# Weight units of a two-branch attention layer: cast from float32 into their slots at the first two uses, stored in bfloat16 at the second

## Chip, cores and metric

One Trainium2 chip; the program runs on 8 cores, each on 20 blocks of 512 tokens of its own, with all weights. The metric is the device time of the slowest core in microseconds.

## What is computed

One encoder layer over ten sequences of 8192 tokens of width 1024 (eight prompt, two sample; 81920 tokens in all). Cut to what matters here:

```python
h = rms_norm(x, g_pre) * (1 + scale) + shift          # scale, shift, gate from c @ w_ada + b_ada
proj = einsum('bsd,de->bse', h, w_in)
qa, ka, va, za, qb, kb, vb, zb, ga, gb = split(proj)
oa = neighbourhood_attention(qa, ka, va, na_rpb) * silu(za)   # 8 heads of 64, window 8 x 16 on a 64-wide grid
ob = sliding_window_attention(qb, kb, vb, sink) * silu(zb)    # 8 query, 2 key heads, |t-s| <= 128
merged = sigmoid(ga) * (oa @ w_pa) + sigmoid(gb) * (ob @ w_pb)
return x + gate * rms_norm(merged @ w_out, g_post)
```

Weights come in float32; the kernel multiplies in bfloat16.

## The kernel before

Each core walks over 20 blocks k of 512 tokens. In a block TensorE alternates attention steps (`qk` and `pv` items) with *fills*, the dense products that write one of four PSUM banks `MM`: projections `QA`, `KA`, `VA`, `KB`, `VB`, `QB`, gates `Z` and `G`, the branch projections `P`, and the output `Y`. `work_order` writes this order out once; every engine walks the same list and handles its own part, and `s_fill` counts the fills that TensorE has finished.

The weights are cut into 17 units (`UNITS`): QA, KA, QB, VA, ZA, ZB, OUT0, OUT1 of 128 x 4096 elements (1 MB in bfloat16), KVB of 128 x 2048, and H0 to H7 of 128 x 3072 (a slice of both gates and both branch projections). Each unit is used once a block (KA, VA and KVB serve the block ahead), so there are 340 uses, in the list `units`. Use j has slot j mod 4 (`NW` = 4) of `wbuf` and may be loaded when use j - 4 has ended (`C.unit_end`). In the order of uses block 0 has the seven units named in `DIRECT` (uses 0 to 6), then QA, KA, VA, KVB, QB and ZA for the second time (7 to 12), then H0 to H7 for the first time (13 to 20), ZB for the second (21), QA, KA and VA for the third, OUT0 and OUT1 for the first (25, 26). H0 to H7 come for the second time as uses 30 to 37, OUT0 and OUT1 as 42 and 43.

Only POOL's DMA queue casts. Before the change:

- `load_direct` (L1086 to L1091) on POOL casts each of the seven `DIRECT` units from float32 straight into its slot at its first use; SP stores the slot in bfloat16 to `bf_*` in DRAM (L1163, L1164) as soon as the cast has landed (`d_wc`), and `d_cv` counts the store.
- The dictionary `casts` (L1099) has POOL cast H0 to H7, OUT0 and OUT1 from DRAM to DRAM (L1155), two units behind each of five items. All H casts are issued together in the run, since POOL passes these items without waiting there.
- Every other use is a plain load of `bf_*` by SP (`load_unit`, L1166 to L1171), which waits for the end of use j - 4, for the store out of that slot where it has one, and up to block 2 for `d_cv` of the unit itself.

SP's queue also carries the start loads, and between the third and fourth plain load the eight loads of `w_ada` for the gate (L1191), which two `gate` fills (L647) use ahead of H0. ScalarE's queue loads x for the norms (L741); POOL's also loads x for the residual (L1097, behind the mT addition L1130 of three of the eight H units) and writes y (L1149). The lines of VectorE and ScalarE are not touched by the change.

Of the kernel before, what the change touches and what calls it, by code (L numbers as in the profile page):

```python
# [14 lines left out]
UNITS = ["QA", "KA", "QB", "KVB", "VA", "ZA", "ZB"] + ["H%d" % f for f in range(8)] + ["OUT0", "OUT1"]  # L15
UI = {nm: i for i, nm in enumerate(UNITS)}
U_W = {nm: 256 if nm == "KVB" else 384 if nm[0] == "H" else 512 for nm in UNITS}
DIRECT = ("KA", "VA", "KVB", "QA", "QB", "ZA", "ZB")
NW = 4
# [285 lines left out]
def build(n_tb):  # L305
# [29 lines left out]
    def sem(name):  # L335
        return es.enter_context(nc.semaphore(name))
# [60 lines left out]
    d_cv = {nm: sem("d_cv_" + nm) for nm in UNITS}  # L397
    d_wc = {nm: sem("d_wc_" + nm) for nm in DIRECT}
    d_wb = [sem("d_wb%d" % s) for s in range(NW)]
# [21 lines left out]
    units = sorted(C.unit, key=C.unit.get)  # L421
    direct = [j for j, (nm, k) in enumerate(units) if nm in DIRECT and nm not in [u[0] for u in units[:j]]]
    n_direct = len(direct)
    assert direct == list(range(n_direct))

# [63 lines left out]
    def pe_prog(e):  # L489
# [6 lines left out]
        def unit_of_work(item):  # L496
            j = C.unit[unit_of(item)]
            if j < n_direct:
                e.wait_ge(d_wc[units[j][0]], 16)
            else:  # L500
                e.wait_ge(d_wb[j % NW], 16 * sum(i % NW == j % NW for i in range(n_direct, j + 1)))
            return weights(j % NW, units[j][0])
# [582 lines left out]
    def pool_prog(e):  # L1085
        def load_direct(j):  # L1086
            nm = units[j][0]
            if j >= NW:
                e.wait_ge(s_fill, C.unit_end[units[j - NW]])
                e.wait_ge(d_cv[units[j - NW][0]], 16)  # L1090
            e.dma_start(out=wbuf[:, j % NW, 0:8 * U_W[nm]], in_=w_unit[nm]).then_inc(d_wc[nm], 16)  # L1091

        def load_xr(i):
            if i < n_own:
                if i >= NXR:
                    e.wait_ge(d_y[i % NXR], 16 * (i // NXR))
                e.dma_start(out=xr[:, i % NXR, :], in_=xe[(i + 2) * 128:(i + 3) * 128, :]).then_inc(d_xr[i % NXR], 16)  # L1097

        casts = {("QA", 1, 0): ("H0", "H1"), ("KA", 2, 0): ("H2", "H3"), ("VA", 2, 0): ("H4", "H5"),  # L1099
                 ("KB", 2): ("H6", "H7"), ("QB", 1, 0): ("OUT0", "OUT1")}  # L1100
        after = {C.unit_end[units[j - NW]] - 1: j for j in range(NW, n_direct)}
        e.memset(small[:, SM_MH:SM_MH + 1], -0.5).then_inc(s_memset, 1)
# [3 lines left out]
        for item in order:  # L1106
# [45 lines left out]
            if C.fill.get(item) in after:  # L1152
                load_direct(after[C.fill[item]])
            for nm in casts.get(item, ()):
                e.dma_start(out=w_bf[nm], in_=w_unit[nm]).then_inc(d_cv[nm], 16)  # L1155
        for xi in range(NXR):
            e.wait_ge(d_y[xi], 16 * len(range(xi, n_own, NXR)))

    def sp_prog(e):
        def load_unit(j):  # L1160
            nm, k = units[j]
            if j < n_direct:
                e.wait_ge(d_wc[nm], 16)  # L1163
                e.dma_start(out=w_bf[nm], in_=wbuf[:, j % NW, 0:8 * U_W[nm]]).then_inc(d_cv[nm], 16)  # L1164
                return
            e.wait_ge(s_fill, C.unit_end[units[j - NW]])  # L1166
            if j - NW < n_direct:
                e.wait_ge(d_cv[units[j - NW][0]], 16)
            if k <= 2:
                e.wait_ge(d_cv[nm], 16)  # L1170
            e.dma_start(out=wbuf[:, j % NW, 0:8 * U_W[nm]], in_=w_bf[nm]).then_inc(d_wb[j % NW], 16)  # L1171

# [7 lines left out]
        for i in (0, 2, 1, 3):  # L1180
            e.dma_start(out=rp[i], in_=rpbx[:, i, :]).then_inc(d_rp, 16)
        for j in range(n_direct):
            load_unit(j)
        for j in range(n_direct, n_direct + 3):
            load_unit(j)
# [4 lines left out]
        for kc in range(8):  # L1190
            e.dma_start(out=gst[kc], in_=wada_r[:, kc, 2048:3072]).then_inc(d_gst, 16)  # L1191
        for j in range(n_direct + 3, len(units)):
            nm, k = units[j]
# [146 lines left out]
```

## Time and profile before

| | us |
|---|---|
| three runs | 2631.55, 2632.22, 2633.85 |
| median | 2632.22 |
| profiled execution, span of the slowest core | 2634.6 |
| spans of the 8 cores | 2624.9 to 2634.6 |
| TensorE busy | 2538.6 (96%) |
| VectorE, ScalarE, POOL busy | 1468.9, 1341.1, 440.4 |
| DMA | 469.71 MB, 178 GB/s in the mean |

The profiled execution has only its span listed, not a time of its own; the span is 2.4 us above the median. TensorE is the engine that sets the end: its idle time is 96 us, and most of it lies in the first 225 us. In the shares of DMA a cast counts by the bytes that it writes (bfloat16), and a queue's share is the time of its packets over 16 engines.

### The profile page before, as it was taken

How to read it: one execution, taken by the hardware profiler on the slowest of the kernel's cores; microseconds unless marked ns; L12 is line 12 of the kernel's file. 1: busy time of each engine (PE TensorE's matmuls, PEld its weight loads, DVE VectorE, ACT ScalarE, POOL GpSimd, SP SyncE). 2: the span in 40 equal slices, each digit the busy share in tenths (PEclk: the TensorE clock that was granted, in tenths of full speed). 3: DMA queues.
4: the chain of work that ended last, by engine and by line, in shares of the span. 5: the costliest groups of instructions: out<-in, count | busy, mean ns of one | idle time of the engine just before them, and what ended most of it. 6: DMA issues, size and time to landing. Idle time of an engine off the chain costs nothing.

```text
span 2634.6 us, 58077 instructions; the slowest of 8 cores (2624.9 to 2634.6 us)
## 1 busy us (share of the span) xinstructions
PE 2538.6 (96%) x19080; PEld 1349.5 (51%) x19080; DVE 1468.9 (56%) x2803; ACT 1341.1 (51%) x2176; POOL 440.4 (17%) x672
## 2 busy tenths in 40 slices
PE   5986999999999999999999999999999999999997
PEld 1442555554555644655645556545556455555443
DVE  1561555656555466665555657545456665555773
ACT  3452555555555555555555555555555555555442
POOL 1000211212121212121111212121212121111122
PEclk9997999999999999999999999999999999999999
DMA  9998545546464646454554546364645454544444
GB/s 262 228 162 173 196 173 172 178 161 208 141 220 139 230 141 205 156 189 153 200 170 168 192 153 202 138 229 138 216 152 194 156 189 160 193 171 151 166 163 144
DMA packets 89950, 469.71 MB, mean 178 GB/s; under 512 B 10216, under 2 KB 10216, under 8 KB 67072
## 3 DMA queue, kind: packets, MB, share of 16 engines
q1 hardware_dynamic: 53040, 322.84, 36.2%
q0 software_dynamic: 24528, 99.10, 13.9%
q10 hardware_dynamic: 12096, 44.05, 4.9%
q8 instruction: 168, 2.75, 0.4%
q14 instruction: 118, 0.97, 0.1%
HBM read 432.36 MB, written 57.18 MB: 186 GB/s over the span
## 4 chain that ended last, share of the span: by engine, by line
PE 92%; DMA 2%; issue 1%; ACT 1%; DVE 1%; another core or an unknown queue 1%; POOL 0%; DVEq 0%; SPq 0%; ACTq 0%; POOLq 0%
PE MM L524 29%; PE MM L529 13%; PE MM L685 11%; PE MM L695 9%; PE MM L514 7%; PE MM L507 6%; PE S L570 3%; PE OB L605 3%; PE S L577 3%; PE OB L616 2%; PE MM L540 1%; PE MM L550 1%; PE MM L668 1%; DMA xr<-xe 1%
## 5 line engine op out<-in xcount | busy, mean ns | idle before, releaser
L524 PE MATMUL MM<-hT,wbuf 128*128 128x512 bf16 x3584 | 847.9, 380 | 2.3 <-ACT hT L770 1.8
L817 ACT ACTIVATE PT<-S 128x1024 bf16<-128x1024 f32 (+1 forms) x560 | 540.4, 965 | 285.9 <-PE S L577 157.1
L795 ACT ACTIVATE th<-MM 128x512 f32<-128x512 f32 x480 | 289.6, 603 | 487.8 <-PE MM L524 336.1
L524 PEld LDWEIGHTS MM<-hT,wbuf 128*128 128x128 bf16 x3584 | 323.1, 98 | 371.9 <-issue 44.4
L529 PE MATMUL MM<-hT,wbuf 128*128 128x256 bf16 x3072 | 367.3, 273 | 2.1 <-ACT hT L770 2.1
L529 PEld LDWEIGHTS MM<-hT,wbuf 128*128 128x128 bf16 x3072 | 288.4, 98 | 54.0 <-issue 19.2
L1130 POOL TENSOR_TENSOR mT<-m 128x512 bf16<-128x512 f32 x160 | 203.2, 1270 | 655.9 <-DVE m L1028 613.5
L685 PE MATMUL MM<-oT,wbuf 128*128 128x512 bf16 x1280 | 311.1, 381 | 1.0 <-DVE oT L1065 1.0
L854 DVE TENSOR_TENSOR PT<-PT,TS 128x1024 bf16<-128x1024 bf16 x230 | 165.4, 719 | 247.4 <-ACT PT L817 246.7
L695 PE MATMUL MM<-wbuf,mT 128*128 128x512 bf16 x1280 | 302.1, 380 | 0.8 <-POOL mT L1130 0.8
L1028 DVE SCALAR_TENSOR_TENSOR m<-th,MM 128x512 f32<-128x512 f32 x320 | 214.1, 685 | 105.4 <-PE MM L685 102.1
L514 PE MATMUL MM<-hT,wbuf 128*128 128x512 bf16 x840 | 201.8, 385 | 35.1 <-DMA wbuf<-bf_KVB 27.8
L878 DVE TENSOR_TENSOR PT<-PT,TN 128x768 bf16<-128x768 bf16 (+1 forms) x160 | 112.5, 703 | 217.9 <-ACT PT L817 217.5
L695 PEld LDWEIGHTS MM<-wbuf,mT 128*128 128x128 bf16 x1280 | 114.6, 98 | 133.9 <-issue 18.5
L805 ACT ACTIVATE ysq<-MM 128x512 bf16<-128x512 f32 x160 | 95.7, 598 | 168.2 <-PE MM L695 166.1
L685 PEld LDWEIGHTS MM<-oT,wbuf 128*128 128x128 bf16 x1280 | 112.3, 98 | 127.5 <-issue 19.4
L1019 DVE SCALAR_TENSOR_TENSOR sz<-th,MM 128x512 bf16<-128x512 f32 x160 | 109.9, 687 | 97.9 <-ACT th L795 96.8
L605 PEld LDWEIGHTS OB<-VA,PT 128*128 128x128 bf16 x2560 | 123.1, 98 | 63.5 <-issue 9.6
L507 PE MATMUL MM<-wbuf,hT 128*128 128x512 bf16 x672 | 155.5, 380 | 0.0
L874 DVE SCALAR_TENSOR_TENSOR PT<-PT,small,TN 128x768 bf16<-128x768 bf16 (+1 forms) x80 | 96.3, 1204 | 94.7 <-ACT PT L817 94.6
L1038 DVE TENSOR_TENSOR t<-MM,GG 128x512 f32<-128x512 f32 x160 | 110.3, 690 | 65.5 <-ACT ysq L805 59.0
L1141 POOL TENSOR_SCALAR small<-small 128x1 f32<-128x1 f32 x80 | 24.0, 300 | 730.4 <-ACT ysq L805 728.9
(130 smaller groups left out, 2546.4 us busy)
## 6 DMA issues: line engine op xcount, KB each, us to landing
wbuf<-bf_H SPq DMA_DIRECT2D x160, 768.0 KB, 5.5
xr<-xe POOLq DMA_DIRECT2D x80, 512.0 KB, 5.4
wbuf<-bf_OUT SPq DMA_DIRECT2D x40, 1024.0 KB, 4.9
y<-xr POOLq DMA_DIRECT2D x80, 512.0 KB, 4.6
xs<-xe ACTq DMA_DIRECT2D x78, 512.0 KB, 6.5
wbuf<-bf_QA SPq DMA_DIRECT2D x19, 1024.0 KB, 6.2
wbuf<-bf_KA SPq DMA_DIRECT2D x19, 1024.0 KB, 5.0
wbuf<-bf_VA SPq DMA_DIRECT2D x19, 1024.0 KB, 5.0
```

Of the source, the lines that this page charges most:

```text
L507: m = e.matmul(bank[:, :], lhsT=lhs(kc), rhs=w[:, kc, :], start=(kc == 0), stop=(kc == 7))
L514: m = e.matmul(bank[:, :], lhsT=w[:, kc, c0:c0 + 128], rhs=hT[:, kc, o:o + 512], start=(kc == 0), stop=(kc == 7))
L524: m = e.matmul(bank[:, :], lhsT=w[:, kc, c0:c0 + 128], rhs=hT[:, kc, o:o + 512], start=(kc == 0), stop=(kc == 7))
L529: m = e.matmul(bank[:, a:a + 256], lhsT=w[:, kc, c0:c0 + 128], rhs=block_tokens(k, kc, a, a + 256), start=(kc == 0), stop=(kc == 7))
L605: m = e.matmul(OB[u % 2][:, j * 65:(j + 1) * 65], lhsT=pt[:, (j % 2) * 2 + j // 2, q:q + 128], rhs=VA[:, (k + g) % 2, b, 4 * x + j, :], st ...
L685: m = e.matmul(bank[:, :], lhsT=w[:, pi * 4 + c, 256:384], rhs=oT[:, k % 2, pi * 4 + c, :], start=(c == 0), stop=(c == 3))
L695: m = e.matmul(bank[:, :], lhsT=mT[:, kc, t * 128:(t + 1) * 128], rhs=w[:, kc, :], start=(kc == 0), stop=(kc == 7))
L795: e.activation(out=th[:, i % 2, :], in_=bank[:, :], func=AF.Tanh, scale=0.5).then_inc(s_th, 1)
L817: e.activation(out=pt, in_=sc, func=AF.Exp).then_inc(s_exp, 1)
L854: e.tensor_tensor(out=pt, in0=pt, in1=TS[:, y, :], op=ALU.mult).then_inc(s_p, 1)
L1028: e.scalar_tensor_tensor(out=m12[:, pi, :], in0=th[:, i % 2, :], scalar=1.0, in1=bank[:, :], op0=ALU.add, op1=ALU.mult).then_inc(s_m, 1)
L1130: e.tensor_tensor(out=mT[:, fc, :], in0=m12[:, 0, :], in1=m12[:, 1, :], op=ALU.add).then_inc(s_mT, 1)
```

## The change

A unit now has three kinds of use. At its first and second (`turn_of` 0 and 1) POOL casts it from float32 into its slot, `d_wc` rising by 16 each time; behind the second SP stores the slot to `bf_*`; from the third on SP loads `bf_*`. This holds for all 17 units, so the casts from DRAM to DRAM and the dictionary `casts` are gone. POOL issues 34 casts into slots instead of 7, each placed behind the item whose fill ends use j - 4. SP issues 17 stores, each after the load of the next use, instead of 7, and 306 plain loads instead of 333. A cast into a slot whose unit has been stored waits for that store, and only then.

```diff
--- before.py
+++ after.py
@@ -15,7 +15,6 @@
 UNITS = ["QA", "KA", "QB", "KVB", "VA", "ZA", "ZB"] + ["H%d" % f for f in range(8)] + ["OUT0", "OUT1"]
 UI = {nm: i for i, nm in enumerate(UNITS)}
 U_W = {nm: 256 if nm == "KVB" else 384 if nm[0] == "H" else 512 for nm in UNITS}
-DIRECT = ("KA", "VA", "KVB", "QA", "QB", "ZA", "ZB")
 NW = 4
 NPT = 3
 NMM = 4
@@ -395,7 +394,7 @@
     ada_bank = [S[0:8, 0:512], S[0:8, 512:1024], OB[0][0:8, :], OB[1][0:8, :]]
 
     d_cv = {nm: sem("d_cv_" + nm) for nm in UNITS}
-    d_wc = {nm: sem("d_wc_" + nm) for nm in DIRECT}
+    d_wc = {nm: sem("d_wc_" + nm) for nm in UNITS}
     d_wb = [sem("d_wb%d" % s) for s in range(NW)]
     d_const, d_cst, d_rp = sem("d_const"), sem("d_cst"), sem("d_rp")
     d_wst = [sem("d_wst%d" % s) for s in range(8)]
@@ -419,9 +418,11 @@
     s_ssy, s_sy, s_ry, s_t1, s_xo = (sem(n) for n in ("ssy", "sy", "ry", "t1", "xo"))
     tab_end = 3 + 24
     units = sorted(C.unit, key=C.unit.get)
-    direct = [j for j, (nm, k) in enumerate(units) if nm in DIRECT and nm not in [u[0] for u in units[:j]]]
-    n_direct = len(direct)
-    assert direct == list(range(n_direct))
+    turn_of = [[u[0] for u in units[:j]].count(nm) for j, (nm, k) in enumerate(units)]
+    cast = [n < 2 for n in turn_of]
+    stored = [n == 1 for n in turn_of]
+    n_early = turn_of.index(1)
+    assert sum(stored) == len(UNITS)
 
     def weights(ws, nm):
         return wbuf[:, ws, 0:8 * U_W[nm]].rearrange("p (a b) -> p a b", a=8)
@@ -495,10 +496,10 @@
 
         def unit_of_work(item):
             j = C.unit[unit_of(item)]
-            if j < n_direct:
-                e.wait_ge(d_wc[units[j][0]], 16)
+            if cast[j]:
+                e.wait_ge(d_wc[units[j][0]], 16 * (turn_of[j] + 1))
             else:
-                e.wait_ge(d_wb[j % NW], 16 * sum(i % NW == j % NW for i in range(n_direct, j + 1)))
+                e.wait_ge(d_wb[j % NW], 16 * sum(not cast[i] for i in range(j % NW, j + 1, NW)))
             return weights(j % NW, units[j][0])
 
         def rows(item, lhs, w):
@@ -1087,7 +1088,8 @@
             nm = units[j][0]
             if j >= NW:
                 e.wait_ge(s_fill, C.unit_end[units[j - NW]])
-                e.wait_ge(d_cv[units[j - NW][0]], 16)
+                if stored[j - NW]:
+                    e.wait_ge(d_cv[units[j - NW][0]], 16)
             e.dma_start(out=wbuf[:, j % NW, 0:8 * U_W[nm]], in_=w_unit[nm]).then_inc(d_wc[nm], 16)
 
         def load_xr(i):
@@ -1096,9 +1098,7 @@
                     e.wait_ge(d_y[i % NXR], 16 * (i // NXR))
                 e.dma_start(out=xr[:, i % NXR, :], in_=xe[(i + 2) * 128:(i + 3) * 128, :]).then_inc(d_xr[i % NXR], 16)
 
-        casts = {("QA", 1, 0): ("H0", "H1"), ("KA", 2, 0): ("H2", "H3"), ("VA", 2, 0): ("H4", "H5"),
-                 ("KB", 2): ("H6", "H7"), ("QB", 1, 0): ("OUT0", "OUT1")}
-        after = {C.unit_end[units[j - NW]] - 1: j for j in range(NW, n_direct)}
+        after = {C.unit_end[units[j - NW]] - 1: j for j in range(NW, len(units)) if cast[j]}
         e.memset(small[:, SM_MH:SM_MH + 1], -0.5).then_inc(s_memset, 1)
         e.memset(VA[:, :, :, :, 64:65], 1.0).then_inc(s_memset, 1)
         e.memset(VB[:, :, :, 64:65], 1.0).then_inc(s_memset, 1)
@@ -1151,24 +1151,26 @@
                     load_xr(i + 2)
             if C.fill.get(item) in after:
                 load_direct(after[C.fill[item]])
-            for nm in casts.get(item, ()):
-                e.dma_start(out=w_bf[nm], in_=w_unit[nm]).then_inc(d_cv[nm], 16)
         for xi in range(NXR):
             e.wait_ge(d_y[xi], 16 * len(range(xi, n_own, NXR)))
 
     def sp_prog(e):
+        def store_unit(j):
+            nm = units[j][0]
+            e.wait_ge(d_wc[nm], 32)
+            e.dma_start(out=w_bf[nm], in_=wbuf[:, j % NW, 0:8 * U_W[nm]]).then_inc(d_cv[nm], 16)
+
         def load_unit(j):
             nm, k = units[j]
-            if j < n_direct:
-                e.wait_ge(d_wc[nm], 16)
-                e.dma_start(out=w_bf[nm], in_=wbuf[:, j % NW, 0:8 * U_W[nm]]).then_inc(d_cv[nm], 16)
-                return
-            e.wait_ge(s_fill, C.unit_end[units[j - NW]])
-            if j - NW < n_direct:
-                e.wait_ge(d_cv[units[j - NW][0]], 16)
-            if k <= 2:
-                e.wait_ge(d_cv[nm], 16)
-            e.dma_start(out=wbuf[:, j % NW, 0:8 * U_W[nm]], in_=w_bf[nm]).then_inc(d_wb[j % NW], 16)
+            if not cast[j]:
+                e.wait_ge(s_fill, C.unit_end[units[j - NW]])
+                if stored[j - NW]:
+                    e.wait_ge(d_cv[units[j - NW][0]], 16)
+                if turn_of[j] == 2:
+                    e.wait_ge(d_cv[nm], 16)
+                e.dma_start(out=wbuf[:, j % NW, 0:8 * U_W[nm]], in_=w_bf[nm]).then_inc(d_wb[j % NW], 16)
+            if j > 0 and stored[j - 1]:
+                store_unit(j - 1)
 
         e.dma_start(out=small[:, SM_IN:SM_END], in_=cin).then_inc(d_const, 16)
         for kc in range(8):
@@ -1179,9 +1181,7 @@
         e.dma_start(out=cb[:, 0:N_CB], in_=cst[:, N_CA:N_CA + N_CB]).then_inc(d_rp, 16)
         for i in (0, 2, 1, 3):
             e.dma_start(out=rp[i], in_=rpbx[:, i, :]).then_inc(d_rp, 16)
-        for j in range(n_direct):
-            load_unit(j)
-        for j in range(n_direct, n_direct + 3):
+        for j in range(n_early + 3):
             load_unit(j)
         e.wait_ge(s_tab, tab_end)
         e.dma_start(out=gp8[:, 0, :], in_=b_gate8).then_inc(d_gp8, 16)
@@ -1189,7 +1189,7 @@
         e.wait_ge(s_xn, 8)
         for kc in range(8):
             e.dma_start(out=gst[kc], in_=wada_r[:, kc, 2048:3072]).then_inc(d_gst, 16)
-        for j in range(n_direct + 3, len(units)):
+        for j in range(n_early + 3, len(units)):
             nm, k = units[j]
             if nm == "H3" and k == 0:
                 e.wait_ge(s_ggrow, 3)
```

POOL's list behind the norms of block 0, before: eight casts DRAM to DRAM stand behind one `NS` item (`small` is a norm's statistic).

```order
L1113 TENSOR_SCALAR small<-small 128x1
L1116 TENSOR_TENSOR small<-small 128x1
L1155 DMA bf_H0<-w_H0 32x12288
L1155 DMA bf_H1<-w_H1 32x12288
L1155 DMA bf_H2<-w_H2 32x12288
L1155 DMA bf_H3<-w_H3 32x12288
L1155 DMA bf_H4<-w_H4 32x12288
L1155 DMA bf_H5<-w_H5 32x12288
L1155 DMA bf_H6<-w_H6 32x12288
L1155 DMA bf_H7<-w_H7 32x12288
```

The same place now, POOL with the second casts of VA, KVB, QB and ZA and the first of H0 to H2:

```order
L1093 DMA wbuf<-w_VA 128x4096
L1113 TENSOR_SCALAR small<-small 128x1
L1116 TENSOR_TENSOR small<-small 128x1
L1093 DMA wbuf<-w_KVB 128x2048
L1093 DMA wbuf<-w_QB 128x4096
L1093 DMA wbuf<-w_ZA 128x4096
L1093 DMA wbuf<-w_H0 128x3072
L1093 DMA wbuf<-w_H1 128x3072
L1113 TENSOR_SCALAR small<-small 128x1
L1116 TENSOR_TENSOR small<-small 128x1
L1093 DMA wbuf<-w_H2 128x3072
```

The burst is gone; each cast stands where its slot comes free. On SP the load of KVB stood behind the eight loads of `w_ada`; now only stores stand there, since KVB's second use is POOL's. SP before, from VA's second use on:

```order
L1171 DMA wbuf<-bf_VA 128x4096
L1187 DMA oT<-b_gate8 8x1024
L1188 DMA oT<-g_post8 8x1024
L1191 DMA xr<-w_ada 128x1024 x3
L1191 DMA t1<-w_ada 128x1024
L1191 DMA GG<-w_ada 128x1024
L1191 DMA m12<-w_ada 128x1024
L1191 DMA mT<-w_ada 128x1024 x2
L1171 DMA wbuf<-bf_KVB 128x2048
L1171 DMA wbuf<-bf_QB 128x4096
```

and now:

```order
L1161 DMA bf_KA<-wbuf 128x4096
L1187 DMA oT<-b_gate8 8x1024
L1188 DMA oT<-g_post8 8x1024
L1191 DMA xr<-w_ada 128x1024 x3
L1191 DMA t1<-w_ada 128x1024
L1191 DMA GG<-w_ada 128x1024
L1191 DMA m12<-w_ada 128x1024
L1191 DMA mT<-w_ada 128x1024 x2
L1161 DMA bf_VA<-wbuf 128x4096
L1161 DMA bf_KVB<-wbuf 128x2048
```

The loads of `w_ada` have the same neighbours in time, but the unit loads behind them have left this queue. Third place, POOL in block 1's H units, now (before, SP had these loads and POOL only the rows that are not casts):

```order
L1093 DMA wbuf<-w_H3 128x3072
L1130 TENSOR_TENSOR mT<-m12 128x512
L1093 DMA wbuf<-w_H4 128x3072
L1113 TENSOR_SCALAR small<-small 128x1
L1116 TENSOR_TENSOR small<-small 128x1
L1130 TENSOR_TENSOR mT<-m12 128x512
L1099 DMA xr<-xe 128x1024
L1093 DMA wbuf<-w_H5 128x3072
L1130 TENSOR_TENSOR mT<-m12 128x512
L1099 DMA xr<-xe 128x1024
L1093 DMA wbuf<-w_H6 128x3072
```

Each H cast stands behind the addition `mT` and, for three units, a load of x.

## Rows read from the trace of the kernel before

**Rows 1.** Head of the page.

```profile
span 2634.6 us, 58077 instructions; the slowest of 8 cores (2624.9 to 2634.6 us)
```

**Rows 2.** Waits of PE, 0 to 330, then 330 to 2640 us (total, times, longest).

```profile
PE MM L514 <- DMA wbuf<-bf_KVB: 27.8, 1, 27.8
...
PE MM L529 <- ACT hT L770: 2.1, 3, 0.9
```

**Rows 3.** Chain at 99 us (start, length), then PE's timeline behind the wait.

```profile
99.83 1.73 PE MM L514 x8
101.56 1.79 PE MM L668 x32
...
221.55 3.57 PE L514 MATMUL MM<-hT,wbuf 128*128 128x512 bf16 x8 [27.82 <-DMA wbuf<-bf_KVB]
...
225.37 2.89 PE L668 MATMUL MM<-wbuf,hT 128*128 128x128 bf16 x32
```

**Rows 4.** Windows: length, busy time of PE, PEld, DVE, ACT, POOL, clock, DMA share, GB/s.

```profile
107.00:194.00 87.00, 75.85 (x584) 37.59 (x582) 58.22 (x124) 54.02 (x81) 8.09 (x17) 0.94 0.99 187
194.00:221.50 27.50, 0.00 (x0) 0.00 (x0) 0.81 (x2) 0.69 (x1) 0.00 (x0) 0.55 0.97 202
265.00:308.00 43.00, 43.00 (x284) 19.35 (x283) 20.41 (x38) 20.81 (x30) 12.08 (x14) 1.00 0.69 230
361.50:425.50 64.00, 64.00 (x525) 36.36 (x525) 30.25 (x58) 34.91 (x52) 14.27 (x21) 1.00 0.68 230
```

**Rows 5.** SP's timeline, 120 to 195 us (start, length of the issue).

```profile
135.84 0.32 SPq L1171 DMA_DIRECT2D wbuf<-bf_VA  x1
...
156.84 0.33 SPq L1171 DMA_DIRECT2D wbuf<-bf_KVB  x1
...
181.43 1.82 SPq L1171 DMA_DIRECT2D wbuf<-bf_ZA  x1
```

**Rows 6.** POOL's timeline, 140 to 232 us.

```profile
142.01 4.00 POOL L1155 DMA_DIRECT2D bf_H<-w_H  x8
```

**Rows 7.** DMA, 156 to 209 us: queue, packets, MB, share; issue, KB, us to landing.

```profile
q0 software_dynamic: 309, 5.24, 85.1%
q1 hardware_dynamic: 304, 1.11, 10.5%
...
wbuf<-bf_KVB SPq DMA_DIRECT2D x1, 512.0 KB, 64.5
```

**Rows 8.** DMA queues, 86 to 100 us, then 108 to 122 us.

```profile
q0 software_dynamic: 111, 0.91, 43.8%
...
q0 software_dynamic: 207, 1.43, 64.6%
q1 hardware_dynamic: 255, 1.95, 33.9%
```

**Rows 9.** DMA queues, 66 to 75 us, then 231.6 to 255 us.

```profile
q1 hardware_dynamic: 446, 2.35, 65.4%
q0 software_dynamic: 160, 0.66, 42.7%
...
q0 software_dynamic: 96, 2.10, 75.3%
```

**Rows 10.** DMA, 361.5 to 425.5 us.

```profile
q1 hardware_dynamic: 1584, 9.44, 44.7%
...
wbuf<-bf_H SPq DMA_DIRECT2D x8, 768.0 KB, 5.5
```

**Rows 11.** SP's timeline, 359 to 426 us.

```profile
361.74 45.69 SPq L1171 DMA_DIRECT2D wbuf<-bf_H  x8
...
419.48 0.32 SPq L1171 DMA_DIRECT2D wbuf<-bf_QA  x1
```

**Rows 12.** SP's timeline at 394 us, then POOL's at 397 us.

```profile
394.80 0.32 SPq L1171 DMA_DIRECT2D wbuf<-bf_H  x1
...
397.27 0.63 POOL L1097 DMA_DIRECT2D xr<-xe  x1
```

## The prediction

> **What bounds the kernel now.** I read the page's head and chain first: the slowest core's span is 2634.6 us [rows 1], 2.4 us above the median run of 2632.22 (its own run time is not listed, so I work out changes on the span and apply them to the median). TensorE works in 96% of it, so only the places where it stands still can give time back. The waits of TensorE show one large one: 27.8 us for the bfloat16 copy of unit KVB, against at most 2.1 us in total for any reason after 330 us [rows 2]. Its timeline shows that the wait costs more than itself: behind it eight matmuls of 512 columns take 3.57 us and thirty-two of 128 take 2.89, where the same pieces took 1.73 and 1.79 earlier [rows 3]. The granted clock is 0.55 over the wait [rows 4]: it has fallen to the lower of its two levels (1.2 GHz), and these matmuls run at it. So the stall costs 27.8 + 1.84 + 1.10 = 30.7 us.
>
> Why is KVB late? Its load is issued at 156.8, long before 193.7 where it is wanted [rows 5], and lands 64.5 us later [rows 7]. At 142 us POOL had put eight H casts, DRAM to DRAM, into its queue at once [rows 6]. DMA share is 0.99 [rows 4]. From 156 to 209 us queue 0 (POOL's) completed 309 packets with 5.24 MB and queue 1 (SP's) 304 packets with 1.11 MB [rows 7]: packet for packet, but a cast's holds 24 KB and takes 3.4 us (0.851 x 16 engines x 53 us / 213 pieces of 24 KB, which is what 5.24 MB makes). Ahead of KVB in queue 1 stand eight loads of w_ada. That burst of casts is what the change removes.
>
> **What it removes.** The ten DRAM casts of H and OUT leave POOL, and no cast now stands in the queue before its slot is free. KVB's second use is cast by POOL when ZB's first use ends (156.8). Queue 0 is empty by then: VA's second cast, issued when its load is now, at 136 [rows 5], needs 8 pieces of 8 KB on each engine at 0.86 us (below), 7 us alone and 14 with a fully loaded queue beside it. KVB needs 3.5 to 7, so it lands at about 166, 27 us early. QB and ZA follow, ZA at 181 [rows 5]; QB is wanted 7 us after 193.7 (KVB's own work, at full clock [rows 3]), ZA after QB, 8 us later by the same spacing. They land in time too. The w_ada rows for the gate, which landed before 222, are wanted 28 us earlier than now, at 217; they now share the engines with pieces of 0.86 us instead of 3.4, so I give this nothing. Gain: **30.7 us**. In exchange six second uses are read here in float32: on each engine five casts of 7 us and one of 3.5, in place of eight H casts of 6.8. No cost.
>
> **What it adds, and where it is not hidden.** First the prices per 8 KB written, on each of 16 engines. Cast from DRAM to SBUF: 0.438 x 16 x 14 / (0.91 MB / 8 KB = 111) = 0.88 us and 0.646 x 16 x 14 / 175 = 0.83; take 0.86 [rows 8]. Store from SBUF: 0.339 x 16 x 14 / 238 = 0.32 [rows 8]. Plain load: 0.447 x 16 x 64 / 1152 = 0.40 [rows 10]. A unit H gives each engine 6 such pieces: cast 5.2 us, plain 2.4, store 1.9.
>
> Block 1 is the tight place: there every H unit is cast (second use) and also stored. The stretch is from the end of OUT1 of block 0, when H0 may be issued, to the point at which H7 is wanted: 361.5 to 425.5 us now, 64 us; eight H loads issue in it, 6.5 us apart [rows 11]. DMA is busy 0.68 of it [rows 4], so 43.5 us. Now add 8 x 2.8 for casts instead of plain loads = 22.2, and 6.5 stores x 1.9 = 12.5 (the last one or two may come after); take off QA's load at 419.5 [rows 11], 3.2, which H7 need not wait for. Sum 75.0 us of DMA in 64 us less 2 for the last landing (a load of H lands in 5.5 us, 2.4 of it work [rows 10]; part of the rest is queueing). Shortage **13 us**, and four slots cannot lend more: each load is issued only when the slot four units back is free. TensorE will wait in pieces of 2 to 5 us ahead of H4 to H7. A stretch bound by DMA loses what DMA lacks, however the waits are cut.
>
> The Trainium skill, DMA: Bandwidth & Descriptors, section Where 436 GB/s comes from, puts the HBM side at about 358 GB/s for a core when both cores of a domain stream. By it the stretch would hold 14.7 + 6.3 (wider reads) + 5.1 (stores) - 1.0 = 25.1 MB, an estimate of 70 us and so of 8 us of waits instead of 13, and 2614.5 in place of my time; the rows here come to 75 and are what I use.
>
> The issue itself moves from SP, which has nothing else to do, to POOL, behind the mT addition and a load of xr: for H5 SP issued at 394.80, POOL is through with xr at 397.90 [rows 12], 3.1 us later. With 18 us between issue and need that matters only where nothing else fills the engines: **2 us** (bounds 0 and 3). What stands behind a waiting POOL is the next mT addition and the norms' rstd; POOL waits for the end of a unit that ScalarE and VectorE have to empty anyway, so 0. A cast into a slot also waits for the store of the unit before it: the store takes 1.9 to 4 us and the unit is used 6 us, but H6 and H7 may wait for stores of late H2 and H3. That is part of the shortage, not a further term.
>
> Block 0, 265 to 308 us: DMA 0.69 of 43 [rows 4] = 29.7; four H casts add 11.2, ZB's cast 3.7, KA's load falls behind the need, -3.2: 41.4 in 41. **1 us** (0 to 5). OUT0 and OUT1 are cast where no H unit is loaded beside them: 0.
>
> Clock: each new wait may bring the lower level back for a few us. While DMA sets the pace a slower TensorE is covered; only the last pays, as after KVB: **2 us** (0 to 4).
>
> Sum: -30.7 + 13 + 2 + 1 + 2 = -12.7 us, 2632.2 - 12.7 = **2619.5**.
>
> **Bounds of the prices.** Cheapest cast seen: 0.427 x 16 x 9 / 81 = 0.76, with the two queues' shares summing to 1.08 [rows 9], so packets overlap. The stretch then needs (75.0 - 48 x 0.10) / 1.08 = 65, a shortage of 3; the rest 0: 2604.5. Dearest cast: DRAM to DRAM, 0.753 x 16 x 23.4 / 256 = 1.10 [rows 9], adding 48 x 0.24 = 11.5, shortage 24.5. Dearest plain piece: 0.105 x 16 x 53 / 135 = 0.66 beside the H casts [rows 7], which would add 39 x 0.34 = 13 to the stores. I take the middle because the new casts have the shape and direction of [rows 8]; both dear ends together (2650) ask for 24 KB pieces that are gone.
>
> **Rivals.**
> A, forecast: KVB's wait goes, 10 to 25 us of waits come in block 1. For it: [rows 4, 8, 11].
> B: DMA keeps up, since packets overlap (shares over 1, [rows 9]) and waits stay under 8 us: 2632.2 - 30.7 + 3 to 8 = about 2605 to 2609. Against it: the plain price of 0.40 us [rows 10] is 330 GB/s and carries 25.1 MB in 76 us, not in 62.
> C, slower: casts with a store behind each cost as DRAM to DRAM casts do, since HBM is written beside the float32 reads on all cores at once: 24.5 + 6.5 (half of the dear stores) + 2 + 3 + 4 = 40 us of waits in block 1's H stretch against 30.7 saved: 2641.5. It decides from waits of 36 us on, a cast of about 1.1 us per 8 KB. Against it: the second stretch of [rows 8] had stores beside the casts and showed 0.83.
> D: between A and C, waits of 25 to 36 us: no change, about 2632. That is also where a KVB still late by some us leads (the change not doing what it says), which I hold unlikely, as queue 0 is short then.
>
> **Chances.** A 0.52, B 0.20, C 0.14, D 0.14. A measurement of this kernel tells about 0.2% (5.3 us) from no change. Faster: A + B = 0.72; same: D = 0.14; slower: C = 0.14. The range reaches from B's best to C: 2604 to 2641.
>
> **What would show it.** Right: no wait of TensorE on wbuf between 190 and 225 us; waits <-DMA wbuf<-w_H in block 1, some 13 us in all, H7's the last; DMA share over 0.95 there; casts of H of 5 us of engine time landing in 10 to 20 us; from block 2 on nothing changed . Wrong: a wait for KVB, QB or ZA of any size; waits in block 0 above 5 us or at OUT0; DMA share in block 1 below 0.9 with waits nonetheless (then issue or stores, not capacity, are the limit); new waits under 8 or over 25 us (the price of a cast is off).

## The result, and the profile after

| | before | after |
|---|---|---|
| median of the runs, us | 2631.77 (7 runs) | 2622.68 (7 runs) |
| lowest and highest, us | 2628.91, 2633.85 | 2620.7, 2626.3 |
| ratio | | 0.9966, 95% interval 0.9955 to 0.9978 |
| span of the profiled run's slowest core, us | 2634.6 (core 7) | 2624.7 (core 5) |

The kernel is 9.1 us faster (0.34%), more than the 0.2% that a measurement tells from nothing. The forecast was 2619.5, 12.7 us less than before: the sign came true, and so did the mechanism up to the end of block 1; the gain was 3.6 us smaller. The profiled run of the change took 2626.3 us, the longest of its seven, so its ends lie some 3.6 us behind the median's. Now and then the cores of a die run at a lower granted clock and take longer; medians, ratios and spreads below leave such runs out.

The waits of TensorE on the slowest core, 60 us to the end (total, times, longest), against [rows 2]:

```profile
PE MM L525 <- DMA wbuf<-w_H: 9.4, 5, 4.0
PE OB L606 <- DVE oabS L898: 6.7, 5, 3.8
```

No wait for KVB, QB or ZA is left. POOL's timeline of the same core shows the new second casts, each where a slot comes free, in place of the burst of [rows 6]:

```profile
135.24 0.60 POOL L1093 DMA_DIRECT2D wbuf<-w_VA  x1 [1.68 <-PE MM L525]
...
156.30 0.60 POOL L1093 DMA_DIRECT2D wbuf<-w_KVB  x1 [15.19 <-PE MM L551]
168.28 0.53 POOL L1093 DMA_DIRECT2D wbuf<-w_QB  x1 [11.38 <-PE MM L525]
180.82 0.53 POOL L1093 DMA_DIRECT2D wbuf<-w_ZA  x1 [12.02 <-PE MM L515]
```

Windows of the slowest core, columns as in [rows 4]: the stretch of the old burst, the old wait, block 0's H units, block 1's H units:

```profile
107.00:194.00 87.00, 76.06 (x587) 37.68 (x586) 57.81 (x124) 54.60 (x81) 7.34 (x15) 0.94 0.92 209
194.00:230.00 36.00, 36.00 (x216) 13.96 (x215) 12.14 (x25) 14.20 (x21) 3.22 (x7) 1.00 0.69 132
238.00:282.00 44.00, 43.82 (x306) 20.35 (x304) 21.49 (x39) 22.77 (x33) 13.38 (x16) 1.00 0.93 200
334.00:400.00 66.00, 59.08 (x444) 32.44 (x443) 26.59 (x51) 31.33 (x46) 16.58 (x25) 0.95 1.02 241
```

Where KVB kept TensorE standing at a clock of 0.55, it now works without a gap at full clock. Block 0's H units just fit (DMA 0.93). In block 1 the DMA share is 1.02, and TensorE loses 6.9 of 66 us. Its timeline there:

```profile
377.53 1.89 PE L525 MATMUL MM<-hT,wbuf 128*128 128x512 bf16 x8 [1.66 <-DMA wbuf<-w_H]
...
387.92 3.57 PE L525 MATMUL MM<-hT,wbuf 128*128 128x512 bf16 x8 [4.04 <-DMA wbuf<-w_H]
...
391.75 2.81 PE L525 MATMUL MM<-hT,wbuf 128*128 128x512 bf16 x8
...
397.66 1.89 PE L525 MATMUL MM<-hT,wbuf 128*128 128x512 bf16 x8 [0.95 <-DMA wbuf<-w_H]
...
406.56 2.91 PE L525 MATMUL MM<-hT,wbuf 128*128 128x512 bf16 x8 [2.45 <-DMA wbuf<-w_H]
```

Behind 1.66 us of standing eight matmuls still take 1.89 us; behind 4.04 they take 3.57, the lower clock, and the next eight 2.81. DMA in 334 to 400 us (packets, MB, share; then issues, KB, median us to landing):

```profile
q0 software_dynamic: 1782, 8.46, 71.1%
q1 hardware_dynamic: 944, 5.24, 19.8%
...
wbuf<-w_H POOLq DMA_DIRECT2D x7, 768.0 KB, 17.9
bf_H<-wbuf SPq DMA_DIRECT2D x7, 768.0 KB, 14.1
```

A plain load of H landed in 5.5 us [rows 10]; a cast takes 17.9 and its store 14.1. POOL's timeline shows that the slots are held by the stores too:

```profile
368.39 0.53 POOL L1093 DMA_DIRECT2D wbuf<-w_H  x1 [2.14 <-DMA bf_H<-wbuf]
...
376.17 0.53 POOL L1093 DMA_DIRECT2D wbuf<-w_H  x1 [4.39 <-DMA bf_H<-wbuf]
...
384.04 0.53 POOL L1093 DMA_DIRECT2D wbuf<-w_H  x1 [4.55 <-DMA bf_H<-wbuf]
```

From the mark that the next paragraph uses, SP's issue of ZA's load at 359.55 us before and at 327.87 after, the first fill of H7 came 65.98 us later before (core 7) and 78.69 us later now (406.56 above). The row before, and the stretch now, from the point at which H0 may be issued:

```profile
425.53 1.89 PE L524 MATMUL MM<-hT,wbuf 128*128 128x512 bf16 x8
```

```profile
330.00:406.50 76.50, 67.19 (x524) 37.14 (x520) 32.54 (x61) 34.90 (x52) 19.88 (x30) 0.96 1.01 243
```

The stretch grew by 12.7 us on this core and by 10.4 to 12.7 on the eight (11.4 in the mean), with a DMA share of 1.01 in it.

**Where the time went.** Once a block SP issues the plain load of ZA at the same point of the order, so these issues mark the blocks. Core 7 before (the slowest there), blocks 0, 1, 2 and 18:

```profile
359.55 0.32 SPq L1171 DMA_DIRECT2D wbuf<-bf_ZA  x1
...
483.21 0.32 SPq L1171 DMA_DIRECT2D wbuf<-bf_ZA  x1
...
606.04 0.32 SPq L1171 DMA_DIRECT2D wbuf<-bf_ZA  x1
...
2453.92 0.32 SPq L1171 DMA_DIRECT2D wbuf<-bf_ZA  x1
```

and core 5 after (the slowest there), the same blocks and block 17:

```profile
327.87 0.32 SPq L1171 DMA_DIRECT2D wbuf<-bf_ZA  x1
...
465.88 0.32 SPq L1171 DMA_DIRECT2D wbuf<-bf_ZA  x1
...
588.66 0.32 SPq L1171 DMA_DIRECT2D wbuf<-bf_ZA  x1
...
2317.98 0.32 SPq L1171 DMA_DIRECT2D wbuf<-bf_ZA  x1
2440.83 0.32 SPq L1171 DMA_DIRECT2D wbuf<-bf_ZA  x1
```

The differences are -31.7, -17.3, -17.4 and -13.1 us, and -9.9 at the end. As the mean of all eight cores they are -29.1, -17.1 and -17.1 for the first three and -14.8 for the span. So the change gains 29 us in block 0, gives 12 back in block 1, nothing in block 2, and then 2.3 us more in the mean of the cores and 7.4 on the slowest. That last part no step of the forecast had.

It lies mostly with the trailing core of each pair (0,1), (2,3), (4,5), (6,7). From the block 2 mark to the end a leading core needs as long as it did: 2025.0 us before (core 5, 2626.7 - 601.66) and 2025.1 after (core 7, 2609.5 - 584.37). The slowest trailing core needs 2028.6 before (core 7, 2634.6 - 606.04) and 2036.0 after (core 5, 2624.7 - 588.66); of the three other trailing cores one needs 2032.5 after and two 2028.4 and 2028.3, as before, and one leading core needs 2029.0. On core 5 the 7.4 us have two places. The step from block 17 to block 18 is 4.9 us longer than on core 7 before (127.6 against 122.7), and the time behind the block 18 mark 3.2 us longer (183.9 against 180.7); all other blocks together are 0.6 us shorter. Over all runs the leading cores end 16 us earlier than before and the trailing ones 11. VectorE's waits on core 5 after, 450 to 2620 us:

```profile
DVE xr L1048 <- DMA xr<-xe: 53.8, 17, 5.4
```

That is the load of x for the fourth residual tile of a block, which POOL issues behind the second output store. Trailing cores have 50 to 54 us of it before and 47 to 57 after, leading ones 20 to 30 and 25 to 33. Most of it costs nothing; the longest ones reach TensorE, here VectorE and then PE in block 18:

```profile
2451.55 1.28 DVE L1048 SCALAR_TENSOR_TENSOR xr<-t,small,xr 128x1024 f32<-128x1024 f32 x1 [4.34 <-DMA xr<-xe]
```

```profile
2455.39 0.71 PE L606 MATMUL OB<-VA,PT 128*128 128x65 bf16 x8 [3.77 <-DVE oabS L898]
...
2456.33 3.05 PE L525 MATMUL MM<-hT,wbuf 128*128 128x512 bf16 x8
```

### The profile page after: what moved, and what is told of

It reads as the page before. It is cut to its first block, busy times and chain, and to the rows that moved or that the text cites. A ratio compares the mean times of both kernels' runs of the same rounds, so it can differ in the third digit from the quotient of the medians.

```text
span 2624.7 us, 58073 instructions; the slowest of 8 cores (2606.4 to 2624.7 us)
## 1 busy us (share of the span) xinstructions
PE 2544.5 (97%) x19080; PEld 1350.1 (51%) x19080; DVE 1469.1 (56%) x2803; ACT 1341.0 (51%) x2176; POOL 454.1 (17%) x689
## 4 chain that ended last, share of the span: by engine, by line
PE 89%; DMA 5%; issue 2%; DVE 2%; ACT 1%; POOL 0%; DVEq 0%; SPq 0%; ACTq 0%; POOLq 0%
PE MM L525 28%; PE MM L530 13%; PE MM L686 10%; PE MM L696 9%; PE MM L515 7%; PE MM L508 6%; PE S L571 3%; PE OB L606 3%; PE S L578 3%; PE OB L617 2%; DMA xr<-xe 2%; DMA wbuf<-w_H 2%; PE MM L541 1%; PE MM L551 1%; PE MM L669 1%
## 5 line engine op out<-in xcount | busy, mean ns | idle before, releaser
L606 PE MATMUL OB<-VA,PT 128*128 128x65 bf16 x2560 | 136.3, 194 | 10.1 <-DVE oabS L898 6.7
```

What stands on the lines that cost most here:

```text
L606: m = e.matmul(OB[u % 2][:, j * 65:(j + 1) * 65], lhsT=pt[:, (j % 2) * 2 + j // 2, q:q + 128], rhs=VA[:, (k + g) % 2, b, 4 * x + j, :], st ...
```

## Experiments

Each is an edit of one of the two kernels; ratios are to the kernel before, run beside it.

**1. The kernel before, its DRAM casts issued only when their item is reached.** Theory: the burst makes KVB late. Rival: any cast beside the loads does.

```diff
+            if item in casts:
+                e.wait_ge(s_fill, C.fill[item] + 1)
             for nm in casts.get(item, ()):
                 e.dma_start(out=w_bf[nm], in_=w_unit[nm]).then_inc(d_cv[nm], 16)
```

> The kernel before with one edit: POOL waits at each of the five items of the dictionary casts until TensorE has finished that fill, so the DRAM to DRAM casts of H and OUT go out two at a time between about 160 and 205 us instead of eight at once at 142. Theory (the burst ahead of KVB's load made the 27.8 us wait): KVB's load meets an empty queue 0 and lands by 170, the wait for it goes; QB and ZA still share the engines with casts of 24 KB pieces, so ZA may come 5 to 9 us late. 2604 to 2612 us. Rival (KVB was late for want of DMA as a whole, or behind the eight w_ada loads in SP's queue, whenever the casts come): the wait stays above 15 us, 2620 or more.

Measured 2628.1, ratio 0.9973 (0.995 to 0.9996), where 2604 to 2612 was expected. TensorE's waits on core 0:

```profile
PE MM L524 <- DMA wbuf<-bf_ZA: 14.8, 1, 14.8
...
PE MM L524 <- DMA wbuf<-bf_QB: 3.2, 1, 3.2
```

The wait for KVB is gone on all cores (its load lands in 4.1 to 6.4 us, not 64.5), so the burst was its cause; but the same casts, issued later, make ZA (7.8 to 16.9 us) and QB late instead. Timing alone is worth a few us. The change has two things beyond it: second uses read float32, and no cast of a unit not yet needed runs beside them. Experiment 2 tells which of them counts.

**2 to 5. Which unit is cast twice, and where it is stored.** Two tables replace the constants, and SP's waits for casts and stores follow them (not shown); the four kernels differ only in the tables. ONCE and FIRST stand for the units that each experiment casts once or stores at the first use.

```diff
+N_CAST = {nm: 1 if nm in ONCE else 2 for nm in UNITS}
+AT_STORE = {nm: 0 if nm in FIRST else 1 for nm in UNITS}
...
-    cast = [n < 2 for n in turn_of]
-    stored = [n == 1 for n in turn_of]
+    cast = [n < N_CAST[nm] for n, (nm, k) in zip(turn_of, units)]
+    stored = [n == AT_STORE[nm] for n, (nm, k) in zip(turn_of, units)]
```

Experiment 2: H and OUT as in the change, the other seven units cast once and stored at the first use.

> The changed kernel, but the first seven units are cast once and stored behind the first use as before; H and OUT are cast twice. Theory (the waits of the changed kernel come from casts and stores of H in block 1, not from the second casts of the seven): same waits on w_H in block 1, about 8 us, and no wait for KVB although it is a plain load behind the w_ada loads again; 2621 to 2625 us, no difference from the changed kernel. Rival (SP's queue order made the old wait): a wait for KVB of 10 us or more comes back, 2632 or more.

Experiment 3: the reverse, H and OUT once and stored at the first use, the seven as in the change.

> The changed kernel, but H and OUT are cast once and stored behind the first use; the seven are cast twice. Theory (DMA work decides in each H stretch: float32 casts and stores): no wait and no fall of the clock in block 1; block 0's H stretch, which has a DMA share of 0.93 now, takes eight stores of 1.9 us more of engine time, so 8 to 12 us of waits there; in all 2618 to 2626 us. Rival 1 (block 0 still has room, since its casts start 40 us ahead of need): waits of 0 to 3 us, 2608 to 2613. Rival 2 (the waits in block 1 come from POOL's late issue): the same late issue in block 0 gives waits there already in the changed kernel, which has none; so this run would be at 2610 too.

Experiment 4: every unit cast twice, but H and OUT stored already at the first use.

> The changed kernel with casts as they are, but the stores of H and OUT stand behind the first use. Theory (DMA work decides): block 1 loses 6.5 stores of 1.9 us from its shortage, its waits fall from some 8 us to 0 to 2; block 0 takes eight stores and gets 8 to 12 us of waits; 2618 to 2626 us. Rival (the waits in block 1 come because a cast must wait for the store out of its slot, while there is DMA time enough): block 1's waits go and block 0's come the same way, but with a DMA share below 0.9 in the stretch where they are.

Experiment 5: H0 to H3, OUT0 and OUT1 once, H4 to H7 and the seven twice.

> The changed kernel, but H0 to H3, OUT0 and OUT1 are cast once and stored behind their first use; H4 to H7 and the seven stay cast twice and stored at the second. Theory (each H stretch has so much DMA work, and the stores of H0 to H3 fall into 200 to 240 us, where TensorE does the gate and DMA is at 0.69): block 1's stretch needs four units x 4.7 us less, 56 us of DMA in 62, so no wait there or one of 2 us at most; block 0 gets 0 to 3 us. Some 10 us of the changed kernel's waits and clock go: 2609 to 2615 us. Rival (halving helps neither stretch, since H4 to H7 alone are enough to fill it): 5 us or more of waits in block 1 and 2618 to 2623 us.

| experiment | median us | ratio | waits for `w_H` on the cores, us |
|---|---|---|---|
| the change | 2622.68 | 0.9966 (0.9955 to 0.9978) | 7.4 to 9.4, block 1 |
| 2, seven once | 2626.89 | 0.9975 (0.9966 to 0.9985) | 7.8 to 16.4, both blocks |
| 3, H and OUT once | 2618.61 | 0.9945 (0.9932 to 0.9959) | 3.0 to 5.4, block 0 |
| 4, H and OUT stored first | 2619.78 | 0.9951 (0.9938 to 0.9964) | 3.7 to 9.3, mostly block 0 |
| 5, H0 to H3 and OUT once | 2617.52 | 0.9929 (0.9905 to 0.9953) | 3.0 to 8.1, both |

Core 5's windows (columns as above), experiment 3:

```profile
238.00:282.00 44.00, 39.46 (x251) 17.17 (x249) 17.52 (x32) 17.53 (x26) 12.12 (x15) 0.96 0.95 204
334.00:400.00 66.00, 66.00 (x533) 37.06 (x530) 34.15 (x67) 35.84 (x55) 16.28 (x25) 1.00 0.67 225
```

and experiment 4:

```profile
238.00:282.00 44.00, 40.34 (x263) 18.10 (x261) 18.08 (x34) 17.03 (x25) 12.12 (x15) 0.92 0.98 236
334.00:400.00 66.00, 65.98 (x534) 37.10 (x532) 32.04 (x61) 34.85 (x52) 18.82 (x30) 1.00 0.99 218
```

Experiment 3 shows that the second H casts with their stores are all of block 1's loss: without both, TensorE works 66.00 of 66 us (65.5 to 66.0 on the eight cores). Experiment 4 separates the two: with the second casts but no stores, DMA is still at 0.99, yet TensorE loses nothing there on this core, and waits 0.2 to 4.5 us on the others. That is what the forecast's sum gives when its 12.5 us of stores are taken off: 62.5 us of work for 62. So the casts just fill the engines, and the stores on top make the waits. Whether they do it by their engine time alone or also by the slots that they hold is not told apart; but the rival of experiment 4, slots held while DMA has time to spare, falls: where block 0 now waits, the DMA share is 0.94 to 0.99 on the eight cores. Stores in block 0 are not free: 3.7 to 4.5 us of PE in 44 on this core, where the change lost 0.2. They are cheaper than expected, 3 to 6 us of waits and not 8 to 12. Experiment 5 splits the load; it has waits of 1.5 and 1.0 us in block 0 and 2.5 and 2.6 in block 1 on core 5 (3.0 to 7.2 in block 1 on the eight cores, where 2 at most was expected). It has the lowest median of the four divisions, above the expected 2609 to 2615, and its interval overlaps that of 3.

Experiment 2 answers what experiment 1 left. Its first seven units are plain loads at their second use again, KVB's behind the eight loads of `w_ada`, and none of them is late: KVB lands in 4.2 to 6.9 us, and TensorE waits for neither KVB nor QB nor ZA on any core. So what cures the stall is that the DRAM to DRAM casts are gone; reading second uses in float32 is not needed for it, and SP's order of loads was not the cause.

It also held a surprise: 14.7 us of waits for H on core 5, 5.15 of them in block 0, where the casts of H are those of the change. Cores 0, 2 and 7 wait 5.1 to 6.5 us there too, the other four 0 to 1.6. No difference in time was expected; the median is 4 us above the change's, though the intervals of the ratios overlap. POOL's and then SP's timeline:

```profile
255.06 0.54 POOL L1095 DMA_DIRECT2D wbuf<-w_H  x1
```

```profile
258.71 0.32 SPq L1173 DMA_DIRECT2D wbuf<-bf_ZB  x1
264.80 0.32 SPq L1173 DMA_DIRECT2D wbuf<-bf_QA  x1
270.81 0.32 SPq L1173 DMA_DIRECT2D wbuf<-bf_KA  x1
```

H7's cast, issued first and needed first, took 20.8 us to land. The three plain loads issued behind it in the other queue took 13.3, 11.4 and 7.9 and shared the engines with it; in the change ZB's is a cast in the same queue behind H7, and no such wait appears (1.2 us on core 6 is the longest). That the order of one queue protects the cast is my reading; these rows show the coincidence and the wait.

**6, 7. The late load of x taken away.** In both kernels the fourth residual tile of each block is not loaded; VectorE waits for the slot's store instead (that edit is not shown). A quarter of the residual is left out.

```diff
-                if item[2] == 1:
-                    load_xr(i + 2)
```

> The changed kernel without POOL's load of x for the fourth residual tile of each block (the tile that VectorE waits for longest; the tile takes whatever the buffer holds, so a quarter of the residual is left out). Theory (the later core of each pair loses 5 to 10 us from block 2 on because this load comes late there and VectorE then holds TensorE up): VectorE's waits for xr fall from some 50 us to under 15, TensorE's waits on oabS to under 2 us, the cores of a pair end nearer to each other, and the time falls by 4 to 9 us to 2614 to 2619. Rival (the later core is late through the first two blocks alone): no more than 2 us less.

> The kernel before without the same load of the fourth residual tile. If the late load costs the changed kernel more than the kernel before (the theory, since its cores of a pair stand further apart), this falls by 1 to 4 us only, to 2630 or so, less than the changed kernel does. Rival (it costs both the same, and the part of the forecast that failed is another one): it falls by the same amount, within 2 us.

The changed kernel so: 2612.09, ratio 0.9911 (0.9887 to 0.9934); the kernel before so: 2627.19, ratio 0.9971 (0.9955 to 0.9986), with its wait for KVB (23.8 on core 5). Medians of the slowest span fall by 10.6 us (2621.1 to 2610.5) and by 6.4 (2632.0 to 2625.6). The changed kernel falls by more than the 4 to 9 us expected, and so does the kernel before (1 to 4 expected). The two cores of a pair, 9.5 us apart in the change and 4.8 before, are then 4.3 and 2.5 apart. Between the two kernels without this load the change is worth 0.60%, some 15 us. This removes 512 KB of traffic per block as well, so it can't tell a late load from one load too many.

**8, 9. The same load, only earlier.** It is issued ahead of the second output store instead of behind it, in the changed kernel and in the kernel before.

```diff
+                if item[2] == 1:
+                    load_xr(i + 2)
                 e.wait_ge(s_xo, i + 1)
                 e.dma_start(out=y[i * 128:(i + 1) * 128, :], in_=xr[:, xi, :]).then_inc(d_y[xi], 16)
-                if item[2] == 1:
-                    load_xr(i + 2)
```

> The changed kernel with POOL's load of the fourth residual tile of each block (xr<-xe) issued ahead of the store of the second output tile instead of behind it, nothing else. Theory (that load is issued late and shares the queues with the store, and VectorE, then PE, waits for it on the core of each pair that runs behind; that costs some 10 us in the changed kernel): the load goes out 1 to 2 us earlier in each block, VectorE's waits for xr (47 to 57 us on cores 1, 2, 5, 6) fall by 20 us or more, PE's waits for oabS fall, and the time is 2618 to 2621, 2 to 4 us below the changed kernel's. Rival (the waits come from the amount that the two cores of a pair move at once, not from when the load is issued): the waits stay within 10 us of what they are, and the time is 2621 to 2625.

> The kernel before with the load of the fourth residual tile issued ahead of the second output store, the same edit that took VectorE's waits for xr from 25 to 57 us to 2 to 5 us in the changed kernel and its time from 2622.7 to 2618.7. Theory (the change's missing gain beyond its own stalls is that the late load costs the changed kernel more than the kernel before): the waits for xr fall here as well, the 27 us of wbuf<-bf_KVB stay, and the time falls by at most 3 us, to 2629 to 2632, so that between the two swapped kernels the change is worth 11 to 13 us instead of 9. Rival (the late load costs both the same): it falls by 4 us or more, to under 2628, and the change is worth 9 us with the swap as without.

The changed kernel so: 2618.67, ratio 0.9945 (0.9931 to 0.9958). VectorE's waits on core 5, where there were 53.8 us:

```profile
DVE xr L1048 <- DMA xr<-xe: 3.6, 1, 3.6
```

PE's waits for `wbuf<-w_H` stay (9.8 on core 5). One wait for x per core is left (2.1 to 5.4), in block 17 on every core. All five runs (2615.18 to 2619.82) lie below all six of experiment 10 (2620.74 to 2625.1), which was run beside them and is the change plus some idle instructions. So the late load costs the changed kernel some 4 us, and it is the moment of issue that counts; the rival (the pair's traffic) falls, as the traffic is the same.

In the kernel before, the waits for x vanish on all cores, KVB's stays (21.3 on core 7), and it runs 2630.0, ratio 0.9986 (0.9975 to 0.9997): 3.7 us less by the ratio, 3.4 by the medians. That is more than the 3 us that my theory allowed and less than the rival's 4, so the two are not told apart: with the swap the change is worth 10.8 us by the ratios, without it 9.1, and the intervals cover both. That the late load costs the changed kernel more than the kernel before is thus not shown.

The same holds for the 7.4 us. In the profiled run core 5 now needs 2025.7 us from the block 2 mark on (2613.6 - 587.86), like a leading core; but this is the fastest of the runs with the swap, and the profiled run of the change is the slowest of its own, so the 10.3 us between them overstate the 4 of the medians. And the pairs stay wider than before with the swap in both kernels: 5.5 us apart against 2.4, where without it they are 9.5 against 4.8. What else holds the trailing cores back in the changed kernel stays open.

**10. POOL's gap in block 17.** On every core of the changed kernel POOL stands once with nothing shown to wait for, in the very block that took 4.9 of the 7.4 us. POOL's timeline, core 5:

```profile
2184.41 0.64 POOL L1149 DMA_DIRECT2D y<-xr  x1 [2.41 <-DVE xr L1048]
...
2191.06 0.62 POOL L1149 DMA_DIRECT2D y<-xr  x1 [4.93 <-issue]
2191.68 0.53 POOL L1099 DMA_DIRECT2D xr<-xe  x1
```

Stores 0 and 1 are 6.65 us apart instead of 4.1, and the step from block 17 to 18 is 127.6 us here (2190.40 to 2317.98) and 124.4 to 127.6 on the eight cores, instead of 122.7. Is it tied to a count of POOL's instructions? Eight memsets of an unused column, each with a wait that is met at once, go ahead of POOL's list:

```diff
+        for n in range(8):
+            e.memset(small[:, SM_END:SM_END + 1], 0.0).then_inc(s_memset, 1)
+            e.wait_ge(s_memset, 4 + n)
```

> The changed kernel with eight one-column memsets of an unused column and eight waits that are met at once ahead of POOL's first item: no other instruction differs. In the changed kernel POOL's second output store of block 17 comes 4.9 us late with no wait shown, on every core, and that block is 124.5 to 127.6 us long instead of 122.8. Theory (the gap stands at a fixed count of POOL's instructions, so that its place follows from how many the change adds): the gap moves to about 16 instructions earlier, into POOL's long wait ahead of block 17's output tiles, block 17's step is 122.8 again, and the time is 2619 to 2621, 2 to 3 us below the changed kernel's. Rival (it belongs to that store or to that time): gap and step stay, 2621 to 2625.

Measured 2622.88, ratio 0.9963 (0.9949 to 0.9976), the change's own time. The gap stayed at the same store:

```profile
2192.94 0.62 POOL L1152 DMA_DIRECT2D y<-xr  x1 [4.92 <-issue]
```

My theory fell. What the runs do show: the transfer that comes late is POOL's 159th in the change, with the pad and with the swap; the 158th in experiment 6, where it comes two blocks later (2429.87); the 131st in the kernel before at 2000 us (only 1.95 us long) and in experiment 7 at 2243 us. It goes with the transfers issued, at a count that depends on which they are, not with instructions. With the swap it stands ahead of the load of x instead of the store, 4.46 us long; the block still takes 123.3 to 125.7 us, and the one wait for x that is left per core lies there. What it is, and what the kernel would gain without it, stays open.

**11, 12. Both parts together.** Experiment 5 with the swap, and with the swap and the pad.

> Four of the H units and both OUT units cast once and stored at their first use (as in the run before with that division, 2617.7), with POOL's load of the fourth residual tile ahead of the second output store. Theory (late load): 2 to 4 us below that run, 2613 to 2616. Rival (amount of a pair): 2616 to 2619.

> The same with the eight memsets and eight waits ahead of POOL's first item as well. Theory (both parts add up): 4 to 7 us below the run without them, 2611 to 2614, and under the three other kernels of this call. Rival (neither does anything): 2616 to 2619, as x_early_swap's rival.

Measured 2613.85 (0.993, 0.9917 to 0.9944) and 2614.93 (0.9944, 0.9915 to 0.9972). The swap gives what was expected (2613 to 2616); the pad adds nothing, as in 10. The division of experiment 5 with the swap has the lowest median here of a kernel that computes everything; beside experiment 8, run at the same time, it is 0.15% lower, with intervals that overlap. Against experiment 5, run at another time, no difference in ratio is shown (0.9929 and 0.993), though its median is 3.7 us lower.

## Why the prediction was right, and where it was wrong

- **The stall, -30.7: right.** No wait between 190 and 225 us, clock 1.00 there. Block 0 is shorter by 29.1 in the mean of the cores (25.2 to 32.5), with block 0's new loss in it; -29.7 was forecast. QB, ZA and the loads of w_ada were in time, as said. Experiments 1 and 2 confirm the burst, and experiment 1 shows that my description was short of one thing: delaying it would not have been enough.
- **Block 1's shortage, 13: right in place, mechanism and nearly in size.** The stretch up to H7 grew by 12.7 us on core 5 and 11.4 in the mean, DMA share 1.01. The prices held. On core 5, 334 to 400 us, the trace has two kinds of packets in queue 0: 950 of 6144 bytes (casts), 0.666 us each in the mean, and 640 of 4096 bytes (x and y), 0.183 us each. So a cast takes 0.89 us per 8 KB (0.86 to 0.89 on the eight cores), where 0.86 was forecast; a store's packets, 768 of 6144 bytes at 0.242 us, give 0.32, as forecast. Queue 0's total of 46.9 us an engine for 8.46 MB would give 0.73 us, but that mixes the casts with the cheaper x and y.
- **"Some 13 us" of waits: too large.** There were 7.4 to 9.4. The stretch grows by the shortage, but not all of it is standing: behind the waits ahead of H7 TensorE runs at the lower clock, 1.68 + 0.92 us on core 5 (387.92 and 391.75), and 9.4 + 2.6 makes 12.0 of the 12.7. The forecast said that such slow work is covered, and did not take it off the waits. Its sign of a wrong price (waits under 8 us) would have misled here on five of the eight cores.
- **The other estimate, 8 us.** The Trainium skill (DMA: Bandwidth & Descriptors, Where 436 GB/s comes from) led to 8 us. That is near the waits, but short of the 12.7 by which the stretch grew; my rows were closer. The rate it names was not reached: 15.91 MB landed in those 66 us, plus 5.8 for the wider reads of the casts in them, is 329 GB/s.
- **POOL's late issue, 2: not seen.** The stretch grew by no more than DMA's shortage. POOL does issue H5 to H7 late, but because of the stores it waits for (2.1, 4.4 and 4.6 us), which the forecast had counted in the shortage with a landing of 1.9 to 4 us; they land in 14.1. Block 1 as a whole grew by 12.1 us in the mean of the cores (14.35 on core 5: 138.01 against 123.66), where 13 + 2 + 2 = 17 was forecast.
- **Block 0, 1: right.** Five cores wait for no unit there, the others 0.9, 1.0 and 1.7 us.
- **Clock behind the last wait, 2: right on core 5.** It loses 1.02 (406.56) and some 0.8 in the smaller pieces. On five cores the eight matmuls behind H7's arrival take 1.89 us and lose nothing.
- **"From block 2 on nothing changed": the step that failed.** The slowest core gave back 7.4 us in the profiled run, 4.9 of them in the block of POOL's gap, and the pairs stand 9.5 us apart instead of 4.8. The late load of x is part of it: it costs the changed kernel some 4 us (experiment 8), but the kernel before 3.4 to 3.7 as well, so it doesn't explain the difference. That stays open. The forecast rested on waits of TensorE alone, of which there are none over 2.1 us before [rows 2]; VectorE's 50 us on the load of x were in the same trace.

Two errors of opposite sign, 5 us too pessimistic in block 1 and 7 too optimistic behind it, left the forecast 3.2 us off the measured median: that it came so near is in part luck. Rival B had nearly the size of the waits (under 8 us), but not its mechanism, since a cast was not cheaper, nor the time. C and D fell.

## What to carry to other kernels

Where a change moves transfers between queues, list the waits of the engines that are *not* the bound in the trace before: one with a late transfer in every block costs something in both kernels, and here an issue moved ahead of a store took 4 us off. When a stretch is short of DMA, look at how much longer the stretch gets and not only at the waits in it, as slow work behind the waits hides a part. And when a queue carries two kinds of transfer, price each by its own packets: the mean of the queue made a cast look 0.16 us per 8 KB cheaper than it was.

## What the runs showed of the hardware

- A cast from DRAM to SBUF costs 0.86 to 0.89 us per 8 KB written and engine in a full stretch; a store beside casts lands in 14.1 us though it needs some 2 of engine time.
- One extra wait of 1.7 us leaves TensorE's clock up (1.89 us for eight matmuls of 512 columns); one of 4.0 puts it at the lower level (3.57, then 2.81).
- POOL stands 4.9 us without a shown reason once in a run of the change (1.95 in the kernel before), at a count of its transfers that sixteen more instructions did not move.
- The two cores of a pair end 9.5 us apart in the change, 4.8 before; with the load of x moved ahead of a store 5.5 and 2.4, though both do the same work.
